# Five more load buffers for the feed-forward weights of a hybrid decoder block

**Profile.** The page is one execution under the profiler, slowest core; times in us unless marked ns, Lnnn a source line. Parts: engine busy times, 40 slices in busy tenths (PEclk is TensorE's granted clock), DMA queues, the critical chain, the costliest instruction groups (busy, mean ns, idle before and its releaser), DMA issues. The chain is left out here.

```text
span 377.8 us, 5415 instructions; the slowest of 8 cores (373.2 to 377.8 us)
## 1 busy us (share of the span) xinstructions
PE 356.3 (94%) x1970; PEld 304.6 (81%) x1970; DVE 298.4 (79%) x421; ACT 249.8 (66%) x383; POOL 46.2 (12%) x57
## 2 busy tenths in 40 slices
PE   3689899999999999999999999999999999999992
PEld 1588688899999998787888998877858888888982
DVE  1887997899973769986868728589679999988785
ACT  4697775465550567965889547367658887877662
POOL 1530006900001000200017402000000000000001
PEclk9999999999999999999999999999999999999998
DMA  7999999966959757997500089759769999999961
GB/s 194 324 333 322 310 326 338 334 207 222 265 151 310 250 169 251 300 340 228 219 0 3 0 245 313 278 199 301 281 172 291 324 349 333 333 295 343 342 222 56
DMA packets 26718, 95.12 MB, mean 252 GB/s; under 512 B 2946, under 2 KB 3074, under 8 KB 26692
## 3 DMA queue, kind: packets, MB, share of 16 engines
q1 hardware_dynamic: 26546, 94.52, 77.0%
q10 hardware_dynamic: 146, 0.27, 0.2%
HBM read 94.25 MB, written 0.52 MB: 251 GB/s over the span
## 5 line engine op out<-in xcount | busy, mean ns | idle before, releaser
L203 ACT ACTIVATE whi<-raw 128x1024 fp32r<-128x1024 f32 (+2 forms) x52 | 53.7, 1035 | 29.2 <-DMA raw<-in_panels 16.3
L210 DVE TENSOR_TENSOR wlo<-xraw,whi 128x1024 fp32r<-128x1024 f32 x50 | 60.5, 1222 | 10.2 <-ACT whi L203 9.4
L210 DVE TENSOR_TENSOR wlo<-raw,whi 128x1024 fp32r<-128x1024 f32 (+2 forms) x53 | 62.9, 1200 | 6.0 <-ACT whi L203 5.6
L203 ACT ACTIVATE whi<-xraw 128x1024 fp32r<-128x1024 f32 x50 | 52.6, 1060 | 13.4 <-PE ps L227 8.7
L225 PE MATMUL ps<-whi,upair 128*128 128x296 f32 (+3 forms) x176 | 59.1, 336 | 1.1 <-DVE wlo L210 1.1
L226 PE MATMUL ps<-wlo,upair 128*128 128x296 f32 (+3 forms) x176 | 58.9, 335 | 0.0
L227 PE MATMUL ps<-whi,upair 128*128 128x296 f32 (+3 forms) x176 | 58.8, 334 | 0.0
L225 PEld LDWEIGHTS ps<-whi,upair 128*128 128x128 f32 x176 | 33.1, 188 | 3.8 <-issue 1.2
L226 PEld LDWEIGHTS ps<-wlo,upair 128*128 128x128 f32 x176 | 33.1, 188 | 1.7
L227 PEld LDWEIGHTS ps<-whi,upair 128*128 128x128 f32 x176 | 33.0, 188 | 1.8
L225 PE MATMUL ps<-whi,u2hi 128*128 128x512 f32 x80 | 32.8, 410 | 0.0
(11 more groups left out here) (285 smaller groups left out, 749.0 us busy)
## 6 DMA issues: line engine op xcount, KB each, us to landing
xraw<-in_panels SPq DMA_DIRECT2D x54, 512.0 KB, 12.5
raw<-in_panels SPq DMA_DIRECT2D x46, 512.0 KB, 10.7
ada_raw<-in_w_ada SPq DMA_DIRECT2D x10, 1024.0 KB, 10.0
gsig<-in_w_ada SPq DMA_DIRECT2D x9, 1024.0 KB, 8.9
ada_raw<-in_panels SPq DMA_DIRECT2D x12, 512.0 KB, 6.9
arena<-in_x SPq DMA_DIRECT2D x8, 512.0 KB, 10.4
raw<-in_w_ada SPq DMA_DIRECT2D x5, 512.0 KB, 5.8
raw<-in_panels SPq DMA_DIRECT2D x4, 384.0 KB, 4.9
```

The costliest lines, as they stand in the source:

```text
L203: act.activation(m.whi[:, rank(n) % SLOTS, 0:width(n)], raw(m, n), ACT.Copy).then_inc(m.w_hi, 1)
L210: dve.tensor_tensor(m.wlo[:, rank(n) % SLOTS, 0:width(n)], raw(m, n), m.whi[:, rank(n) % SLOTS, 0:width(n)], ALU.subtract).then_inc(m.w_lo, 1)
```

**Old kernel.**

- time, median of 2 runs: 378.67 us (378.58 to 378.77)
- the profiled execution's own time: 379.59 us
- its span on the slowest core (core 3): 377.8 us
- spans of the eight cores: 373.2 to 377.8 us
- TensorE matmul busy: 356.3 us (94%)
- VectorE busy: 298.4 us (79%)
- ScalarE busy: 249.8 us (66%)
- DMA: 95.12 MB, mean 252 GB/s
- loads into `xraw`: 54 of 512 KB, median 12.5 us from issue to landing
- loads into `raw` from the panels: 46 of 512 KB, median 10.7 us

**Reference program.**

```python
y = jax.nn.sigmoid(gate_m) * y_m + jax.nn.sigmoid(gate_a) * y_a
h = h + gt1 * (y @ w_out[l])

u2 = rmsnorm(h, g_ffn[l]) * (1.0 + sc2) + sh2
gu = u2 @ w_ffn_in[l]
g_, up = gu[..., :D_FF], gu[..., D_FF:]
h = h + gt2 * ((jax.nn.silu(g_) * up) @ w_ffn_out[l])
return rmsnorm(h, g_final)
```

**Patch.** The mixer's buffers are free in the tail, and `extra`, five buffers of 128 x 1024 float32, is allocated there. The 66 panels of the tail go round over seventeen buffers: five in `extra`, then the eight of `xraw`, then the four of `raw`. The semaphores of the five new buffers are those that counted the landing of tiles of `x` in the first stage, and start from one landing (`x_tile`). What each panel is used for, and in what order, stays.

```diff
--- before.py
+++ after.py
@@ -52,7 +52,7 @@
 PLAIN = range(P_FI, P_FI + 4)
 
 LVW, LVK, VW = LW + MD, 3, (MH - 1) * MD
-RAW, GRAW, XRAW, SLOTS = 4, 4, 8, 4
+RAW, GRAW, XRAW, EXTRA, SLOTS = 4, 4, 8, 5, 4
 EIGHT = (4, 5, 6, 7, 2, 3, 0, 1)
 FREED = (7, 6, 4, 5, 0, 1, 2, 3)
 
@@ -149,15 +149,19 @@
         return (n - P_OM) % RAW
     if n < P_BM:
         return EIGHT[(n - P_QL) % (RAW + GRAW)]
-    slot = (n - P_BM) % (RAW + XRAW)
-    return slot if n < P_FI + RAW + XRAW or slot < RAW else RAW + (slot - RAW + XRAW // 2) % XRAW
+    if n < P_FI:
+        return (n - P_BM) % (RAW + XRAW)
+
+    i = (n - P_FI) % (RAW + XRAW + EXTRA)
+    return RAW + XRAW + i if i < EXTRA else RAW + i - EXTRA if i < EXTRA + XRAW else i - EXTRA - XRAW
 
 
 def raw_slot(n):
 
     slot = slot_of(n)
     late = sum(i % LATE_RING == slot for i in range(LATE)) if slot < RAW and n >= P_BM else 0
-    return slot, sum(slot_of(p) == slot for p in range(n)) + late
+    x_tile = int(slot >= RAW + XRAW)
+    return slot, sum(slot_of(p) == slot for p in range(n)) + late + x_tile
 
 
 def late_raw(n):
@@ -170,6 +174,8 @@
     slot = slot_of(n)
     if slot < RAW:
         return m.raw[:, slot, 0:width(n)]
+    if slot >= RAW + XRAW:
+        return m.extra[:, slot - RAW - XRAW, 0:width(n)]
     return m.graw[:, slot - RAW, 0:width(n)] if n < P_BM else m.xraw[:, FREED[slot - RAW], 0:width(n)]
 
 
@@ -292,6 +298,7 @@
         c_spread, ada_first = sem("c_spread"), sem("ada_first")
         pos_landed = sem("pos_landed")
         x_landed = [sem(f"x_landed{t}") for t in range(NC)]
+        m.raw_landed += x_landed[0:EXTRA]
         c_landed, ada_landed, ada_done = sem("c_landed"), [sem(f"ada_landed{i}") for i in range(ADA_SLOTS)], sem("ada_done")
         c_sig, c_sil, sq_done, rms_ready, x_normed = sem("c_sig"), sem("c_sil"), sem("sq_done"), sem("rms_ready"), sem("x_normed")
         ready = sem("pool_ready")
@@ -1315,6 +1322,7 @@
         alloc = lambda name, shape, dt=F32: ctx.enter_context(nc.sbuf_tensor(name, shape, dt))
         sem = lambda name: nc.alloc_semaphore(name)
         xown, final = alloc("xown", [P, D]), alloc("final", [P, D])
+        m.extra = alloc("extra", [P, EXTRA, PW])
         gt1, gt2, aff2 = alloc("gt1", [P, D]), alloc("gt2", [P, D]), m.aff2
         ym, ya, h, hn = (m.arena[:, i * D:(i + 1) * D] for i in range(4))
         yhi, ylo = alloc("yhi", [P, KT, P], F32R), alloc("ylo", [P, KT, P], F32R)
```

**Effect.** The kernel needs nearly the same time, 0.29% less.

The changed kernel takes 0.9971 of the time of the kernel before, with a 95% interval of 0.9958 to 0.9984; of 378.67 us that is 1.1 us less, 377.6 us. Executions in which one die was granted a lower clock than the other are left out on both sides. The profiled execution took 377.57 us, its slowest core (core 2) 375.6 us, and the eight cores 372.5 to 375.6 us.

The account below looks back on a forecast made before the run. The prediction took TensorE to bound the feed-forward stage, where the change acts. It subtracted 0.7 us of TensorE's gaps from 378.67 us to get 378.0 us, with a range of 376.8 to 378.9 us.

Parts of the forecast that it names:

- The bound: Feed-forward stage: TensorE bounds it, busy 10.00 of 10 us from 350 to 360 us; little earlier landing on the path.
- The lead: Start of the tail: five more panels, about 7.7 us, fill idle DMA time; last panel lands near 358 us, not 366.
- TensorE's gaps: Feed-forward stage, slowest core: the largest gap and a few smaller hitches, put together at 0.7 us saved.
- the largest one named: TensorE gap of 0.39 us ending at 341.87 us, ended by VectorE, late behind a split that waited for a load.
- No product, split or chain at the end gets shorter.: End of the kernel: no saving claimed beyond the 0.7 us of TensorE's gaps.
- The way to the other side: Around 250 to 275 us: earlier loads crowd transfers or VectorE and ScalarE accesses; half a microsecond lost, 379.2 us.

Follow-up runs that it names:

- the four experiments: Half of ten panels loaded in the kernel before: 0.9993; changed kernel with five buffers unused: 1.0006, five filled once: 0.9999, two in place of five: 0.9987.

**Why the prediction was right, and where it was short.**

The forecast was 378.0 us (376.8 to 378.9), 0.7 us less than before; measured were 1.1 us less, 377.6 us.

**The main cause.** The gain is the removal of late loads; TensorE's gaps from them lay between 338 and 366 us. At a granted clock of 1.00 a feed-forward panel takes 1.53 us to load and 1.40 us to use, so the loads fall behind. Before, ScalarE's splits waited 2.4 to 8.2 us per core for them, the stage's matmuls took 96.1 to 98.4 us and the output was issued 4.0 to 4.4 us after the last one; with the change the waits are 0.0 us, the matmuls take 96.1 to 96.2 us on all eight cores, and the output follows after 3.7 to 3.8 us. With no new buffer, but only half of each of ten panels loaded, 2.6 MB fewer bytes in the middle of the stage (so that the kernel leaves out part of the weights), the waits also vanished, every core took 96.1 to 96.2 us and the ratio was 0.9958 (0.9938 to 0.9979); with the five buffers allocated and unused the waits stayed at 3.3 to 8.2 us, the matmuls took up to 98.6 us and the ratio was 0.9990 (0.9969 to 1.0011).

**The bound was right.** It was said that TensorE bounds the stage and that little of the new lead lies on the path. Five panels moved the end of the loads forward by 6 to 7 us of the stage, and 1.1 us of time came out. The DMA share of 0.99 from 350 to 360 us before, beside a TensorE that is 10.00 of 10 us busy shows two resources near the same pace, not a kernel that waits for memory.

**The lead was right.** It was said that five loads, about 7.7 us, would move into DMA time that was idle at 270 to 280 us, and that the last panel would land near 358 us instead of 366. The share there rose from 0.41 to 1.01, and the last traffic of the loads ends at 358.5 us on the slowest core, where it ended at 365.75 us. Part of these 7.25 us is not the buffers': the stage began 1.1 us earlier in that execution, so 6.2 us of it are the lead.

**TensorE's gaps, put at 0.7 us on the slowest core, were sized well for one core and not for the rest.** Core 3, the slowest, lost 0.85 us (96.97 us of matmuls, 96.12 us on the same core after), in several gaps: of the largest one named, 0.39 us, 0.15 us stays in the changed kernel; core 4 lost 1.9 us, core 5 1.7 us and core 1 2.2 us. Core 3 was the slowest because its stage began last, at 273.5 us where the others began from 269.9 us on, and not because its loads were the latest. The time is that of the slowest of eight, in which the start of the stage and the stalls add up, so gaps read on one core of one execution are a sample, and that 0.7 us came close to the measured 1.1 us is partly luck.

**The step that failed: "No product, split or chain at the end gets shorter."** The chain at the end did. From the last matmul to the issue of the output core 3 took 4.24 us before and 3.80 us after, and the other cores gained 0.3 to 0.7 us. The last panel landed at 366.3 us, its split on VectorE ended at 368.6 us, and the first residual, next in VectorE's program, began 1.88 us before the last matmul; with the change it begins 2.34 us before it on this core. GpSimd multiplies that residual's result, and so began 0.32 us before the last matmul instead of 0.77 us. Its multiplication thus met the next addition of VectorE, which ends 0.27 to 0.30 us after GpSimd does on every core before and after: it took 1.07 us and now takes 0.64 us on core 3. No run took GpSimd's multiplication away, so this last link rests on the traces alone. VectorE's second residual was not late: it starts 0.3 us before the last matmul in both kernels. That the late load reached the end was to be seen in the chain of waits before: its last transfer led to the split, to the first residual and to GpSimd, and not to a matmul. On core 3 the two terms are 0.85 + 0.44 = 1.3 us, and on core 4 they are 1.85 + 0.41 = 2.3 us; the 1.1 us of the kernel is the gain of the slowest of eight cores over many executions, and need not equal either.

**The way to the other side did not occur.** It was that earlier loads crowd transfers or memory accesses around 250 to 275 us. TensorE is busy 34.30 of the 35 us from 240 to 275 us on the slowest core before and on the one after, and the DMA rate in the full stretch is unchanged (342 and 343 GB/s).

**Where the gain ends.** On a chip with a granted clock of 0.81 in most of this stage, a panel takes 1.57 us to use and 1.56 us to load. There twelve buffers were enough: with the five allocated and unused no split waited for a load, and the kernel ran at 1.0006 (0.9990 to 1.0022) of the time before. The change itself was not run there; with the five filled once the ratio was 0.9999 (0.9986 to 1.0012), and with two in place of five 0.9987 (0.9976 to 0.9997), which no wait explains and which stays open.

**What to carry to other kernels.**

When loading a tile takes slightly longer than using it, buffers are worth what the lead they add saves at the end of the stage, not what they move: subtract time per use from time per load, multiply by the number of tiles, and compare with the lead that is there at the start, less the time by which a tile must land before its use. Here an estimate gives 0.13 us times the 54 loads behind the first twelve, or 7 us of lead lost, and five more buffers brought the loads 6 to 7 us forward. When a load is late, follow it through each in-order engine behind it: work that needs no load at all, like the residual here, may stand behind the late split, and what waits for that work on another engine may then run at a worse moment. Read such waits on every core, since the slowest one is made of a late start and a late load together, and ask at which clock the balance holds.

**What the runs showed of the hardware.**

The matmul of 512 columns does not scale with the granted clock. At 0.81 (about 1.95 GHz) one starts every 0.262 us, which is 512 / 1.95 GHz = 0.263 us. At 1.00 (2.4 GHz) one column per cycle would be 0.213 us, and one starts every 0.233 us. So the lower clock, 19% below the other, cost 12% in the pace (0.262 / 0.233). The stretch grew by 10 to 11% (96.2 us against 106.2 to 107.0 us with the five unused); there the granted clock was 0.89 to 0.93 from 285 to 300 us, 0.81 from 300 to 340 us, and 0.92 to 1.00 again from 380 us on. What holds the pace at 0.233 us was not isolated.

An addition of VectorE on 128 x 256 float32 in SBUF took 0.42 us with GpSimd idle and 0.56 to 1.28 us where it ran into a multiplication of GpSimd (128 x 512, 1.27 to 1.30 us on the slowest cores), and ended 0.27 to 0.30 us after that one each time, in sixteen core traces. No run isolated it.

Two chips ran the same kernel before in 379.31 and 402.24 us. At the lower clock no split of the twelve-buffer kernel waited for a load, so the four experiments there could not tell the causes apart.
